# Sample group of dilated attention: four batches on four column groups, queries padded to 32 columns

**Trace summary.** One profiled execution on the slowest core, in us unless ns is written; L12 is line 12 of the kernel. 1 busy time (PEld: TensorE's weight loads), 2 busy tenths in 40 slices (PEclk: granted clock), 3 DMA queues, 4 the chain that ended last, 5 costly groups with the idle time before them and its releaser, 6 DMA issues.

```text
span 3270.9 us, 55111 instructions
## 1 busy us (share of the span) xinstructions
PE 3029.4 (93%) x22232; PEld 2822.0 (86%) x22232; DVE 1471.1 (45%) x2111; ACT 1148.2 (35%) x1631; POOL 253.8 (8%) x388
## 2 busy tenths in 40 slices
PE   6999998999997979999999899999898689899996
PEld 5799997988896849899999689999896468899996
DVE  4544424787877134354432534432432332544423
ACT  3433322555554333243322323332213232333322
POOL 0000000122222110000000000000001120000000
PEclk9999999999998999999999899999999798999998
DMA  6433232242332342222322242322323411232321
GB/s 206 131 88 90 83 89 66 78 111 80 101 100 75 116 169 78 77 71 83 90 86 88 69 131 85 90 87 83 120 83 138 151 46 53 61 90 83 88 88 51
DMA packets 444958, 306.48 MB, mean 94 GB/s; under 512 B 12516, under 2 KB 415644, under 8 KB 444700
## 3 DMA queue, kind: packets, MB, share of 16 engines
q1 hardware_dynamic: 421780, 231.03, 24.5%
q0 software_dynamic: 19744, 69.48, 6.3%
q10 hardware_dynamic: 3328, 4.47, 0.4%
HBM read 282.73 MB, written 22.20 MB: 93 GB/s over the span
## 4 chain that ended last, share of the span: by engine, by line
PE 81%; DVE 10%; issue 3%; ACT 3%; DMA 2%; ACTq 0%; POOL 0%; SPq 0%; DVEq 0%; POOLq 0%
PE PS L986 60%; PE PS L1055 5%; PE PS L1236 4%; PE PS L1032 2%; DVE yT L1547 1%; DVE rb L1532 1%; PE PS L1128 1%; PE PS L1150 1%; PE PS L1418 1%; PE PS L1488 1%; DMA kvn<-kvs 1%; PE PS L1169 1%; DVE Lh L1871 1%; DVE wlo L1528 1%; DVE Lh L1873 1%
## 5 line engine op out<-in xcount | busy, mean ns | idle before, releaser
L1528 DVE TENSOR_TENSOR wlo<-raw,whi 128x1024 fp32r<-128x1024 f32 (+2 forms) x401 | 488.6, 1218 | 763.2 <-ACT whi L557 753.0
L986 PE MATMUL PS<-hH,whi 128*128 128x272 f32 x3280 | 682.1, 289 | 15.1 <-DVE hL L1543 7.6
L986 PE MATMUL PS<-hH,wlo 128*128 128x272 f32 x3280 | 681.0, 289 | 0.0
L986 PE MATMUL PS<-hL,whi 128*128 128x272 f32 x3280 | 678.1, 288 | 0.0
L557 ACT ACTIVATE whi<-raw 128x1024 fp32r<-128x1024 f32 (+2 forms) x401 | 412.8, 1029 | 624.8 <-PE PS L986 551.7
L986 PEld LDWEIGHTS PS<-hH,whi 128*128 128x128 f32 x3280 | 518.5, 189 | 17.8 <-issue 16.3
L986 PEld LDWEIGHTS PS<-hL,whi 128*128 128x128 f32 x3280 | 517.5, 189 | 0.0
L986 PEld LDWEIGHTS PS<-hH,wlo 128*128 128x128 f32 x3280 | 514.0, 190 | 0.0
L986 PE MATMUL PS<-H,whi 128*128 128x272 f32 x1984 | 411.4, 289 | 5.7 <-DVE L L1976 2.5
L986 PE MATMUL PS<-H,wlo 128*128 128x272 f32 x1984 | 412.0, 289 | 0.0
L986 PE MATMUL PS<-L,whi 128*128 128x272 f32 x1984 | 410.3, 288 | 0.0
(11 more groups left out here) (369 smaller groups left out, 3429.4 us busy)
## 6 DMA issues: line engine op xcount, KB each, us to landing
raw<-in_w_ffn_gu SPq DMA_DIRECT2D x176, 512.0 KB, 3.9
kvr<-in_cache_mem_kv POOLq DMA_DIRECT2D x32, 1024.0 KB, 8.7
raw<-in_w_in_a SPq DMA_DIRECT2D x57, 512.0 KB, 4.0
raw<-in_w_ffn_down SPq DMA_DIRECT2D x64, 448.0 KB, 3.8
rawm<-in_w_mem_kv SPq DMA_DIRECT2D x32, 512.0 KB, 4.7
raw<-in_w_ffn_down SPq DMA_DIRECT2D x32, 512.0 KB, 4.1
raw<-in_w_out_a SPq DMA_DIRECT2D x24, 512.0 KB, 3.9
raw<-in_w_in_b SPq DMA_DIRECT2D x20, 512.0 KB, 3.9
```

Source lines behind the costliest of these rows:

```text
L986: mm = pe.matmul(PS[:, bank + h, 0:HT], w[:, slot, k * P:(k + 1) * P], x[:, h * HT:(h + 1) * HT], start=first and w is whi and x is hi_k, ...
L1528: dve.tensor_tensor(wlo[:, slot, 0:nk * P], src, whi[:, slot, 0:nk * P].bitcast(F32), ALU.subtract).then_inc(s["w_lo"], 1)
```

**Old kernel.**

| what | value |
|---|---|
| median of three runs | 3270.42 us |
| the profiled execution, its own time | 3272.59 us |
| its span | 3270.9 us |
| TensorE matmul busy | 3029.4 us (93%) |
| TensorE's share of the chain that ended last | 81% |
| mean granted TensorE clock | 0.962 of full |
| sample scores, from the end of the prompt part to the last of them | 2658.6 to 2690.6 us |
| sample values | 2699.0 to 2723.4 us |

**Task.**

```python
def dilated_sample(q, kv_ext, slopes, window, dil):
    b, T = q.shape[:2]
    Lb = kv_ext.shape[1] - T
    nk = window // dil
    j = jnp.arange(nk + 1)
    idx = Lb + jnp.arange(T)[:, None] - dil * j[None, :]
    valid = idx >= 0
    kvg = kv_ext[:, jnp.maximum(idx, 0)]
    qg = q.reshape(b, T, DIL_KVH, DIL_QPK, DIL_HD)
    s = jnp.einsum('btkgh,btjkh->btkgj', qg, kvg[:, :, :, 0]).astype(jnp.float32) * (DIL_HD ** -0.5)
    bias = -slopes.reshape(DIL_KVH, DIL_QPK)[:, :, None] * (dil * j).astype(jnp.float32)
    s = jnp.where(valid[:, None, None, :], s + bias, -jnp.inf)
    lse = jax.nn.logsumexp(s, axis=-1)
    p = jnp.exp(s - lse[..., None])
    o = jnp.einsum('btkgj,btjkh->btkgh', p, kvg[:, :, :, 1].astype(jnp.float32))
    return o.reshape(b, T, DIL_QH, DIL_HD), lse.reshape(b, T, DIL_QH)
```

**Patch.** The partitions of the sample queries are ordered anew: batch b has rows 32 (b mod 4) + 16 (b div 4) to 15 further. QZD holds 32 columns for each batch instead of 128, so each matmul writes 32 partitions of PSUM, and four batches in a row write to four column groups. The steps go through four batches for one K/V head, then the other head; six steps of transposed keys are kept (KTb2 adds two buffers) instead of four, six steps are transposed ahead instead of two, and scores are done four steps at a time. The value loads follow the new order of the steps.

```diff
--- before.py
+++ after.py
@@ -75,7 +75,7 @@
     for w, dil in DILS:
         ok = (dist >= 0) & (dist <= w) & (dist % dil == 0)
         tabs.append(np.where(ok, dist, BIG))
-    t, b = (p % NT)[:, None], (p // (NT * QH))[:, None]
+    t, b = (p % NT)[:, None], (p // 16 % 2 * 4 + p // 32)[:, None]
     e = np.arange(P)[None, :]
     c1 = np.where(e >= t, 128 + t - e, BIG)
     e = np.arange(256)[None, :]
@@ -382,10 +382,12 @@
         dr = A3("dr", [P, 2])
         di = A3("di", [P, 2])
         ss_at = M20 + NB * 4 * 256 * 4 + 2 * GD * SEQ * 4
-        QZD = at("QZD", [P, 2 * GD, NB, P], H0)
+        QZD = at("QZD", [P, 2 * GD, NB, 32], H0)
         PTn = at("PTn", [NS, GD, P], ss_at + 10 * P * 4)
         Od = at("Od", [P, 256], ss_at + 10 * P * 4 + GD * P * 4)
         KTb = at("KTb", [P, 4, NEW0], H0 + (NCH * GD * 512 + NDIL + GD * 512) * 4)
+        KTb2 = at("KTb2", [P, 2, NEW0], H0 + 2 * GD * NB * 32 * 4)
+        KTbs = [KTb[:, j, :] for j in range(4)] + [KTb2[:, j, :] for j in range(2)]
         OLD = ((0, 0, P), (1, P, 3 * P), (2, 3 * P, NEW0))
 
         def spans(i):
@@ -944,9 +946,9 @@
                     head_out(15)
                     for st in range(16):
                         act.wait_ge(s["dks_tr"], st + 1)
-                        if st >= 4:
-                            act.wait_ge(s["dss_ready"], st - 3)
-                        act.activation(KTb[:, st % 4, :], PS[:, st % 3, 0:NEW0], ACT.Copy).then_inc(s["dks_ev"], 1)
+                        if st >= 6:
+                            act.wait_ge(s["dss_ready"], (st - 6) // 4 + 1)
+                        act.activation(KTbs[st % 6], PS[:, st % 3, 0:NEW0], ACT.Copy).then_inc(s["dks_ev"], 1)
                     expo(16)
                     act.wait_ge(s["do_ready"], 17)
                     act.activation(Od[:, :], PS[:, 2, 0:256], ACT.Copy).then_inc(s["do_ev"], 1)
@@ -1449,7 +1451,9 @@
                     pe.wait_ge(s["ds_ev"], 16)
 
                     def rows_of(st):
-                        b, kv = st // 2, st % 2
+
+
+                        b, kv = st // 8 * 4 + st % 4, st // 4 % 2
                         if st >= 3:
                             pe.wait_ge(s["dks_ev"], st - 2)
                         for sl in range(4):
@@ -1457,16 +1461,17 @@
                             tr = pe.transpose(PS[:, st % 3, sl * P:sl * P + m], Kc[0:m, b, sl, kv * P:(kv + 1) * P], ident[0:m, 0:m])
                         tr.then_inc(s["dks_tr"], 1)
 
-                    rows_of(0)
-                    rows_of(1)
+                    for st in range(6):
+                        rows_of(st)
                     pe.wait_ge(s["qd_done"], 1)
-                    for st in range(16):
-                        if st + 2 < 16:
-                            rows_of(st + 2)
-                        pe.wait_ge(s["dks_ev"], st + 1)
+                    for i in range(4):
+                        pe.wait_ge(s["dks_ev"], 4 * i + 4)
                         for g, c0, c1 in OLD:
-                            mm = pe.matmul(PS[:, 3 + g, 0:c1 - c0], QZD[:, 2 * g + st % 2, st // 2, :], KTb[:, st % 4, c0:c1], start=st == 0, stop=st == 15)
+                            for q in range(4):
+                                mm = pe.matmul(PS[32 * q:32 * q + 32, 3 + g, 0:c1 - c0], QZD[:, 2 * g + i % 2, i // 2 * 4 + q, :], KTbs[(4 * i + q) % 6][:, c0:c1], start=i == 0, stop=i == 3)
                         mm.then_inc(s["dss_ready"], 1)
+                        for st in range(4 * i + 6, min(4 * i + 10, 16)):
+                            rows_of(st)
                     pe.wait_ge(s["do_ev"], 16)
                     pe.wait_ge(s["qn_done"], 1)
                     for g in range(GD):
@@ -1482,10 +1487,11 @@
                     tr.then_inc(s["dptr"], 1)
                     pe.wait_ge(s["dpt_ev"], 17)
                     pe.wait_ge(s["dv_in"], (2 * NB + NT) * 16)
-                    for b in range(NB):
+                    for a in range(2):
                         for sl in range(4):
                             m = P if sl < 3 else 64
-                            pe.matmul(PS[:, 2, 0:256], QZD[0:m, sl, b, :], Kc[0:m, b, sl, :], start=b == 0 and sl == 0, stop=False)
+                            for q in range(4):
+                                pe.matmul(PS[32 * q:32 * q + 32, 2, 0:256], QZD[0:m, sl, 4 * a + q, :], Kc[0:m, 4 * a + q, sl, :], start=a == 0 and sl == 0, stop=False)
                     for g in range(GD):
                         mm = pe.matmul(PS[:, 2, 0:256], PTn[:, g, :], kvn[:, g * 512 + 256:(g + 1) * 512], start=False, stop=g == GD - 1)
                     mm.then_inc(s["do_ready"], 1)
@@ -2037,13 +2043,12 @@
                     dve.wait_ge(s["dptr"], 17)
                     for sl in range(4):
                         m = P if sl < 3 else 64
-                        z = QZD[0:m, sl]
-                        dve.tensor_copy(bass.AP(z.tensor, z.offset, [list(z.ap[0]), [P + 16, NB], [1, 16]]), PS[0:m, 0, sl * P:(sl + 1) * P].rearrange("p (b r) -> p b r", b=NB))
+                        dve.tensor_copy(by_batch(QZD[0:m, sl], (144, 2), (32, 4), (1, 16)), by_batch(PS[0:m, 0, sl * P:(sl + 1) * P], (16, 2), (32, 4), (1, 16)))
                     dve.tensor_copy(PTn[:, :, :].rearrange("p g r -> p (g r)"), PS[0:NS, 1, 0:GD * P]).then_inc(s["dpt_ev"], 1)
                     dve.wait_ge(s["dptr"], 18)
                     for h in range(QH):
-                        src = PS[:, 3, (h // 2) * P:(h // 2 + 1) * P].rearrange("p (b h t) -> p b h t", b=NB, h=QH)[:, :, h, :]
-                        ins = dve.tensor_copy(M1[:, h, SEQ:T].rearrange("p (b t) -> p b t", b=NB), src)
+                        c = (h // 2) * P + h * NT
+                        ins = dve.tensor_copy(by_batch(M1[:, h, SEQ:T], (16, 2), (NT, 4), (1, NT)), by_batch(PS[:, 3, c:], (16, 2), (32, 4), (1, NT)))
                     ins.then_inc(s["dil_done"], 1)
                     for k in range(12):
                         dve.wait_ge(s["hi_ready"], n.t + k + 1)
@@ -2258,26 +2263,26 @@
                 pool.dma_start(Kc[:, :, 1 + t, :], win[1][:, t * P:(t + 1) * P, 0, :].rearrange("b p n -> p b n")).then_inc(s["dks_in"], 16)
             far_rows(0)
 
-            def sample_queries(dst, batch_step, done):
+            def sample_queries(dst, rows, batches, done):
                 for g in range(GD):
                     for kv in range(KVH):
                         z = dst[:, 2 * g + kv]
-                        q = M1[:, 12 + g * QH + 2 * kv:12 + g * QH + 2 * kv + 2, SEQ:T]
                         for h in range(2):
-                            ins = pool.tensor_copy(bass.AP(z.tensor, z.offset + (2 * kv + h) * NT, [list(z.ap[0]), [batch_step, NB], [1, NT]]),
-                                                   q[:, h, :].rearrange("p (b t) -> p b t", b=NB))
+                            q = M1[:, 12 + g * QH + 2 * kv + h, SEQ:T]
+                            o = bass.AP(z.tensor, z.offset + (2 * kv + h) * NT, [list(z.ap[0]), [rows, 2], [batches, 4], [1, NT]])
+                            ins = pool.tensor_copy(o, by_batch(q, (16, 2), (NT, 4), (1, NT)))
                 ins.then_inc(s[done], 1)
 
             pool.memset(QN[:, :, :], 0.0).then_inc(s["qs_zero"], 1)
             pool.wait_ge(s["qs_zero"], 1)
-            sample_queries(QN, 16, "qn_done")
+            sample_queries(QN, 16, 32, "qn_done")
             pool.wait_ge(s["do_ready"], 16)
             pool.memset(QZD[:, 0:GD, :, :], 0.0).then_inc(s["qs_zero"], 1)
             pool.wait_ge(s["qs_zero"], 3)
-            sample_queries(QZD, P + 16, "qd_done")
+            sample_queries(QZD, 144, 32, "qd_done")
             for b in range(NB):
 
-                pool.wait_ge(s["dks_tr"], 2 * b + 2)
+                pool.wait_ge(s["dks_tr"], b // 4 * 8 + 5 + b % 4)
                 pool.dma_start(Kc[:, b, 0, :], win[0][b, :, 1, :]).then_inc(s["dv_in"], 16)
                 pool.dma_start(Kc[:, b, 1:3, :], win[1][b, :, 1, :].rearrange("(t p) n -> p t n", p=P)).then_inc(s["dv_in"], 16)
             far_rows(1)
```

**Effect.** The edit saved 1.0% of the run time.

| | before | after |
|---|---|---|
| median | 3269.79 us (3264.65 to 3271.12, 4 runs) | 3235.74 us (3227.89 to 3237.15, 4 runs) |
| profiled execution, its own time | 3272.59 us | 3237.15 us |
| its span | 3270.9 us | 3235.4 us |
| first key transpose to first score of the new rows | 2658.61 to 2690.47: 31.86 us | 2659.91 to 2675.03: 15.12 us |
| from there to the first value matmul | 8.52 us | 9.06 us |

The ratio of the times is 0.9895, with a 95% interval of 0.9878 to 0.9911: about 34 us, 29 to 40, were gained. In the two profiled executions the difference is 35.5 us: 16.74 in the score stage, 18.11 in the values, 2.5 in what follows, less 0.5 ahead of the values and less 1.3 us by which this execution came later to the stage, through code that the change does not touch.

A forecast was written before the change was run, and what follows sets the result against it. The prediction took TensorE to bound the kernel where the change acts. Its terms, 15.8 + 12.5 - 2 - 1, gave 25 us off 3270.4, so 3245 us, between 3236 and 3255.

The forecast's parts named there:

- late value loads: Value loads of batches 4 to 7, issued only from the 13th step on: a wait of 0 to 2 us, 1 in the sum.
- the rate of 67 ns a record: Line elsewhere with 32 weight columns on four column groups: 16 records in 1.07 us, so 64 value records 4.3 us at full clock.
- The value term: Value matmuls: 64 records go from 24.40 us to 8.6 at half clock, 15.8 us saved.
- The score term: Score stage: overlapped scores, shorter query zeroing and transposes done meanwhile, counted as 12.5 us saved.
- the forecast's own parts, 10 and 4: Score stage: 10 us saved by overlapped scores, about 4 more by zeroing cut to a quarter with six transpose steps meanwhile.
- a rate called an upper bound: Scores: 67 ns a record, from the wide record, puts 24 records at 1.6 us instead of 4.1.
- the give-back of 2 us: Output projection: the half clock that value matmuls used to sit through now reaches into it, costing about 2 us.

**Why the prediction was right in direction and 9 us short.**

The main cause of the gain is that matmuls on four column groups in turn overlap (a group is the 32 weight columns whose results go to one quarter of the PSUM partitions; each matmul leaves two records in the trace). In the values it is shown at one clock: with TensorE kept busy through the softmax in both kernels, 64 wide records take 17.02 us and 64 narrow ones in turn 4.07. With the narrow ones ordered so that four matmuls in a row stay on one column group, a record takes 245 ns at full clock against 64, at the same width. In the scores, 24 records all on one column group take 3.16 us and in turn 0.90; the stage is 9.07 us longer without the turns. The PSUM bank is not what decides: three matmuls in a row on one group and in three banks still start one after another. The Trainium skill, "TensorEngine Tiling (Array Packing)", section Tiling Modes, says that different tiles can load weights and multiply in parallel; the trace agrees. The same page of the Trainium skill, section Overview, gives "up to 4×" for a dimension of at most 32; 17.02 over 4.07 is 4.2, slightly more, and of this 245 over 64 ns, 3.8, are the overlap, while the rest is that a narrow record by itself is a little cheaper.

The prediction said 3245 us, between 3236 and 3255; the median is 3235.74, just below that. Step by step, by the two profiled executions:

| step, as forecast | forecast | measured | |
|---|---|---|---|
| value matmuls, 24.4 us down to 8.6, half clock throughout | -15.8 | -18.1 | half clock ended after 4.8 us: 6.22 |
| scores overlapped, shorter zeroing, transposes meanwhile | -12.5 | -16.7 | no half clock in the stage; 24 records in 0.90 us, not 1.6 |
| half clock reaches into the output projection | +2 | 0 in its first 83 us | did not happen |
| all behind that, code untouched | 0 | -2.5 | granted clock higher there |
| late value loads | +1 | +0.5 | right |
| arrival at the stage, code untouched | 0 | +1.3 | varies by execution |

The mechanism was right: the column groups overlap, and the rate of 67 ns a record, read from a line elsewhere in the kernel, was borne out (64 ns in the values at full clock). Two things were mis-sized: the half clock, in three terms and each time the same way, and the score records.

The value term took the half clock for all of the stage. Its true size is 6.22 us, of which 4.07 would be needed at full clock.

The score term was put at 12.5 us, where the forecast's own parts, 10 and 4, gave 14; the rest was left for a half clock that might stay and for ScalarE's evictions. It measured 16.7. Four steps of scores were put at 1.6 us, by a rate called an upper bound, and took 0.90 (37 ns a record): 2.8 us more over four blocks. The half clock, which had cost the kernel before about 3 us here, went altogether. About 2.5 us came back: transposes in a row take 0.68 us a step against 0.54 between scores, and the last block waits 0.6 us for an eviction. The idle 4.1 us in front of the scores, which the change closes, are enough to bring the half clock: with the idle time put back by two added memsets, 9.8 us at half clock came back and the stage grew by 8.2 us. The Trainium skill, "TensorE: Matmul & The Clock Gate", Part 1, says that the clock is throttled by default and activity releases it; the trace agrees in that the clock was 1.00 in the stage without the gap and 0.50 after a gap of 4.05 us, though with TensorE busy all the while it took 9.8 us to come back.

And the give-back of 2 us rested on the thought that the half clock of the value stage lasts for a fixed time of work that would move on into the projection. It lasted 4.8 us in the narrow matmuls and was over before they were. The projection had its own fall in both kernels, about 3.4 us in each, right after the wait for the last copies, and its first 83 us took the same time, 83.19 and 83.21 us. The last 2.5 us of the difference lie behind that, in untouched code, where the granted clock was higher; the late arrival of 1.3 us comes from untouched code too. Without both, the change itself brought 34.3 us in these two executions, 9 more than the forecast of 25.

Split by cause, in this order of steps, the score stage's 16.7 us are 3.1 for the schedule alone (128 columns wide, old zeroing), 4.6 more for narrow matmuls on one column group with the short zeroing (with which the last 1.4 us of idle time and the half clock behind them went too), and 9.1 for the overlap. The value stage's 18.1 are 13.0 at equal, full clock, and 5.1 because fewer microseconds of work lie under the half clock. The look-ahead, which a reader of the diff may take for the main thing, is the smallest part.

What stays open: why the half clock lasted 15.8 us in the wide value matmuls and 4.8 or less in the narrow ones. It has followed width, not overlap, in these single executions: the kernel whose narrow matmuls stay on one column group four in a row also left it after about 3 us. No run was made to tell its causes apart. Open too is why transposes in a row take longer than between scores.

**What to carry to other kernels.**

A matmul with 32 of 128 weight columns and 256 moving columns costs nearly as much as a full one when its neighbours in the queue write to the same column group (245 ns a record against 266); it costs a quarter when each goes to another group (64 ns). So both are needed, the small width and the order. And an idle gap of TensorE is to be priced twice: 4 us of it cost 8 here, since the next stretch ran at half the clock; whoever closes a gap should count the clock as a gain.

**What the runs showed of the hardware.**

- Column groups overlap across a longer run than a pair: with the group changing only after every six score records, 24 of them took 1.63 us, against 3.16 on one group and 0.90 when it changes after every two. In the values, with a change after every eight longer records, nothing was left of it (245 ns each). The two differ in more than length: in the values the number of key rows also changes from 64 to 128 at every change of group. Which of the two it is was not tried.
- Records on one column group follow one another whichever bank they write to, but a record on the next group can start before an earlier one on the old group has: with six score records to a group, the next group's first started at 0.25 us, the old group's fourth at 0.46.
- After a gap of 4.05 us without matmuls the half clock lasted 9.8 us though TensorE was busy all the while, mostly with transposes and narrow matmuls. In the values it lasted 4.8 us behind the same softmax behind which it had lasted 15.8. And a gap of 1.38 us in front of wide score matmuls was enough for a fall: the clock was 0.64 in the 4 us around it, and 24 score records took 5.38 us instead of 3.65.
- Wide score matmuls in blocks of four steps at full clock took 3.65 us for 24 records; in the old order, one step between transposes, 4 times 1.02.
